# Attention groups of a decoder trunk: new order of the projections, rotation shared between ScalarE and VectorE

**Profiler page.** One profiled execution on the slowest core, in us unless ns is written; L12 is line 12 of the kernel. 1 busy time (PEld: TensorE's weight loads), 2 busy tenths in 40 slices (PEclk: granted clock), 3 DMA queues, 4 the chain that ended last, 5 costly groups with the idle time before them and its releaser, 6 DMA issues.

```text
span 1638.9 us, 24799 instructions
## 1 busy us (share of the span) xinstructions
PE 1589.3 (97%) x9354; PEld 1381.4 (84%) x9354; DVE 1322.9 (81%) x1209; ACT 1009.3 (62%) x845; POOL 88.6 (5%) x43
## 2 busy tenths in 40 slices
PE   6998999989999999999999999999999999999997
PEld 6996999979999897888888888888888888888886
DVE  5786554559889896798888888888988888988887
ACT  5564433343434444577777777777777777777775
POOL 0000000004122130000000000000000000000000
PEclk9999999989999999999999999999999999999999
DMA  7353555544153245799999999999999999999992
GB/s 281 118 190 131 197 188 180 210 161 193 65 205 128 103 155 198 300 358 371 382 380 370 389 372 368 394 362 371 392 359 370 405 365 369 386 376 374 409 361 101
DMA packets 66236, 466.35 MB, mean 285 GB/s; under 512 B 7408, under 2 KB 7664, under 8 KB 11152
## 3 DMA queue, kind: packets, MB, share of 16 engines
q1 hardware_dynamic: 64224, 458.80, 71.9%
q0 software_dynamic: 1968, 6.95, 1.7%
HBM read 459.43 MB, written 6.29 MB: 284 GB/s over the span
## 4 chain that ended last, share of the span: by engine, by line
PE 61%; issue 34%; POOL 4%; DVE 1%; ACT 0%; POOLq 0%; DVEq 0%
PE ps L559 19%; PE ps L560 19%; PE ps L561 19%; POOL arena L1742 4%; PE ps L872 1%; DVE split L1244 1%; PE ps L856 0%; PE ps L750 0%; PE ps L918 0%; DVE arena L1450 0%; PE ps L765 0%; PE ps L740 0%; ACT hn L939 0%; PE ps L813 0%; PE ps L837 0%
## 5 line engine op out<-in xcount | busy, mean ns | idle before, releaser
L1244 DVE TENSOR_TENSOR split<-raw,split 128x2048 fp32r<-128x2048 f32 x373 | 860.9, 2314 | 168.2 <-ACT split L954 163.0
L954 ACT CAST split<-raw 128x2048 fp32r<-128x2048 f32 x373 | 712.5, 1911 | 289.7 <-PE ps L561 288.6
L559 PE MATMUL ps<-split,frarena 128*128 128x512 f32 (+1 forms) x1656 | 632.1, 382 | 3.2 <-DVE frarena L1380 2.0
L560 PE MATMUL ps<-split,frarena 128*128 128x512 f32 (+1 forms) x1656 | 628.3, 379 | 0.0
L561 PE MATMUL ps<-split,frarena 128*128 128x512 f32 (+1 forms) x1656 | 626.5, 378 | 0.0
L559 PEld LDWEIGHTS ps<-split,frarena 128*128 128x128 f32 x1656 | 311.0, 188 | 63.6 <-DVE split L1244 3.9
L561 PEld LDWEIGHTS ps<-split,frarena 128*128 128x128 f32 x1656 | 311.1, 188 | 59.0
L560 PEld LDWEIGHTS ps<-split,frarena 128*128 128x128 f32 x1656 | 311.3, 188 | 56.6
L559 PE MATMUL ps<-hT,split 128*128 128x256 f32 x672 | 190.8, 284 | 7.9 <-DVE hT L1263 6.4
L561 PE MATMUL ps<-hT,split 128*128 128x256 f32 x672 | 189.3, 282 | 0.0
L560 PE MATMUL ps<-hT,split 128*128 128x256 f32 x672 | 189.3, 282 | 0.0
(11 more groups left out here) (210 smaller groups left out, 1209.8 us busy)
## 6 DMA issues: line engine op xcount, KB each, us to landing
raw<-in_moe_w_gate SPq DMA_DIRECT2D x96, 1024.0 KB, 6.6
raw<-in_moe_w_up SPq DMA_DIRECT2D x96, 1024.0 KB, 6.8
raw<-in_moe_w_down SPq DMA_DIRECT2D x88, 1024.0 KB, 6.9
raw<-in_w_kv SPq DMA_DIRECT2D x24, 1024.0 KB, 5.8
raw<-in_hgrn_w_in SPq DMA_DIRECT2D x16, 1024.0 KB, 6.2
cst<-in_moe_w_up SPq DMA_DIRECT2D x16, 1024.0 KB, 7.3
cst<-in_moe_w_down SPq DMA_DIRECT2D x16, 1024.0 KB, 5.6
raw<-in_dil_w_q SPq DMA_DIRECT2D x12, 1024.0 KB, 8.6
```

What stands on the lines that cost most here:

```text
L559: mm(out, stationary(0), moving(0), start=start, stop=False, **more)
L560: mm(out, stationary(0), moving(1), start=False, stop=False, **more)
L954: nc.scalar.copy(split[:, SPLIT_OF[n], 0, :], raw_of(n)).then_inc(hi_ready, 1)
L1244: v.tensor_tensor(split[:, s, 1, :], raw_of(n), split[:, s, 0, :].bitcast(F32), ALU.subtract).then_inc(split_ready, 1)
```

**Timings so far.**

- time, median of 3 (lowest to highest): 1637.88 us (1633.45 to 1638.71)
- profiled execution: time / span: 1640.71 us / 1638.9 us
- mean granted clock of TensorE: 0.992 of full speed
- busy: PE / VectorE / ScalarE / GpSimd: 97% / 81% / 62% / 5%
- TensorE waiting between 360 and 640 us, all lines: 12.9 us
- GpSimd's additions of the rotation (128x512): 20 of 3397 ns

**Reference program.**

```python
def rope(t, pos):
    half = t.shape[-1] // 2
    inv_freq = ROPE_THETA ** (-jnp.arange(half, dtype=jnp.float32) / half)
    ang = pos.astype(jnp.float32)[:, None] * inv_freq[None, :]
    cos = jnp.cos(ang)[None, :, None, :]
    sin = jnp.sin(ang)[None, :, None, :]
    tf = t.astype(jnp.float32)
    t1, t2 = tf[..., :half], tf[..., half:]
    return jnp.concatenate([t1 * cos - t2 * sin, t2 * cos + t1 * sin], axis=-1)
...
def shared_kv(h, kv_norm, w_kv, pos):
    B, S, _ = h.shape
    kv = (rms_norm(h, kv_norm) @ w_kv).reshape(B, S, 2, N_BRANCH, ATT_HEADS, ATT_HEAD_DIM)
    keys = [rope(kv[:, :, 0, i], pos) for i in range(N_BRANCH)]
    values = [kv[:, :, 1, i].astype(jnp.float32) for i in range(N_BRANCH)]
    return keys, values
...
def dilated_mixer(h, w_q, w_out, keys, values, pos):
    B, S, _ = h.shape
    q = (h @ w_q).reshape(B, S, N_BRANCH, ATT_HEADS, ATT_HEAD_DIM)
    outs, lses = [], []
    for i, (_, dil) in enumerate(DILATED_BRANCHES):
        o_i, lse_i = dilated_branch(rope(q[:, :, i], pos) * ATT_SCALE, keys[i], values[i], dil)
        outs.append(o_i)
        lses.append(lse_i)
    wts = jax.nn.softmax(jnp.stack(lses, axis=0), axis=0)
    o = jnp.sum(wts[..., None] * jnp.stack(outs, axis=0), axis=0)
    return o.reshape(B, S, D_MODEL).astype(h.dtype) @ w_out
```

**Patch.** All keys and queries are projected first, each into a bank of its own; the three value tiles follow at the end of the projections and between the parts of the attention. ScalarE copies the four quarters of a tile across partitions (`turn_halves`), after which VectorE does three operations of 128x512: times cosine, times sine in place, sum. The signs of the sine table are exchanged to match. GpSimd adds no more. `rot` has two buffers. `scores(2)` and `scores(3)` come before `values(0)` and `values(1)`. At the boundary from recurrence to dense mixer 8 and 5 products of the identity with itself are added around the transposes, at the one from dense mixer to attention 8 before them.

```diff
-ATT = [("k", 0), ("q", 0), ("k", 1), ("v", 0), ("q", 1), ("k", 2), ("q", 2), ("v", 1), ("v", 2)]
-V_BANKS = [2, 3, 0]
+ATT = [("k", 0), ("q", 0), ("k", 1), ("q", 1), ("k", 2), ("q", 2), ("v", 0), ("v", 1), ("v", 2)]
+KQ_BANKS = [0, 4, 5, 6, 7, 1]
+V_BANKS = [2, 0, 0]
...
-        rot = take(2, S)
-        prob = [take(2, NBR * P), gain[:, :, :].rearrange("p a b -> p (a b)")[:, 0:4 * NBR * P].rearrange("p (a b) -> p a b", a=2)]
+        flat_gain = gain[:, :, :].rearrange("p a b -> p (a b)")
+        rot = [take(2, S), flat_gain[:, 4 * NBR * P:4 * NBR * P + 2 * S].rearrange("p (a b) -> p a b", a=2)]
+        prob = [take(2, NBR * P), flat_gain[:, 0:4 * NBR * P].rearrange("p (a b) -> p a b", a=2)]
...
+            keep_busy(7, 8)
             transposed_norm(1)
+            keep_busy(0, 5)
...
+            keep_busy(7, 8)
             transposed_norm(2)
             pe.wait_ge(hT_ready[2], 4 * TT)
             def head_group(g, more):
 
 
-                kq = 1
-                for n in range(1, 8):
-                    kind, b = ATT[n]
-                    if kind == "v":
-                        token_major(V_BANKS[b], AT + n, hTkv, g, 9)
-                        continue
-                    if kq == 1:
-                        pe.wait_ge(o_evac, g * UNITS + 1)
-                    else:
-                        pe.wait_ge(kq_read, g * 6 + (kq - 1))
-                    feature_major(kq % 2, AT + n, hTkv if kind == "k" else hT, g, 9)
-                    kq += 1
+                feature_major(KQ_BANKS[1], AT + 1, hT, g, 9)
+                feature_major(KQ_BANKS[2], AT + 2, hTkv, g, 9)
+                feature_major(KQ_BANKS[3], AT + 3, hT, g, 9)
+                feature_major(KQ_BANKS[4], AT + 4, hTkv, g, 9)
+                pe.wait_ge(o_evac, g * UNITS + 1)
+                feature_major(KQ_BANKS[5], AT + 5, hT, g, 9)
+                token_major(V_BANKS[0], AT + 6, hTkv, g, 9)
 
                 def scores(u):
 
@@ -750,12 +751,16 @@
                             last = nc.tensor.transpose(score_bank(u, x, j * P, P), prob[qt][:, x, j * P:(j + 1) * P], ident)
                         last.then_inc(pT_ready, 1)
 
-                def values(u):
-
-                    pair, qt = unit(u)
+                def copied(u):
+
                     turned = (2, 3, 5, 6)[u]
                     pe.wait_ge(pT_dve, g * 6 + turned)
                     pe.wait_ge(pT_act, g * 6 + turned)
+
+                def values(u):
+
+                    pair, qt = unit(u)
+                    copied(u)
                     pe.wait_ge(o_evac, g * UNITS + (u + 1))
                     n = NBR * (qt + 1)
                     for j in range(n):
@@ -769,20 +774,23 @@
 
                 pe.wait_ge(rope_done, g * 6 + 6)
                 scores(0)
-                pe.wait_ge(va_copied, g * 3 + 2)
+                pe.wait_ge(va_copied, g * 3 + 1)
                 scores(1)
-                pe.wait_ge(kq_read, g * 6 + 5)
-                token_major(V_BANKS[2], AT + 8, hTkv, g, 9)
+                token_major(V_BANKS[1], AT + 7, hTkv, g, 9)
                 turn(0)
                 turn(1)
+                pe.wait_ge(va_copied, g * 3 + 2)
+                token_major(V_BANKS[2], AT + 8, hTkv, g, 9)
+                copied(0)
+                scores(2)
                 pe.wait_ge(va_copied, g * 3 + 3)
                 values(0)
-                scores(2)
-                values(1)
+                copied(1)
                 scores(3)
                 if more:
                     feature_major(0, AT + 9, hTkv, g, 9)
                 turn(2)
+                values(1)
                 turn(3)
                 values(2)
                 values(3)
...
+            def turn_halves(j, n, g=0, per=0):
+
+                used(n, g, per)
+                if j > 1:
+                    act.wait_ge(rope_done, g * 6 + (j - 1))
+                for q in range(4):
+                    x, y = 32 * q, 32 * (q ^ 1)
+                    last = nc.scalar.copy(rot[j % 2][y:y + 32], bank(KQ_BANKS[j]).rearrange("p (a b) -> p a b", a=2)[x:x + 32])
+                last.then_inc(kq_turned, 1)
+
             def head_group(g, more):
 
                 def exps(u):
@@ -1108,39 +1126,44 @@
                     nc.scalar.copy(mixedT[:, bass.ds(g * 2 + pair, 1), qt * P:(qt + 1) * P].rearrange("p x s -> p (x s)"),
                                    ps[:, 512 + u * P:512 + (u + 1) * P]).then_inc(o_evac, 1)
 
-                for n in range(2, 6):
-                    hi(AT + n, g, 9)
-                value_copy(0)
-                for n in range(6, 10):
-                    hi(AT + n, g, 9)
+                hi(AT + 2, g, 9)
+                for j in range(1, 6):
+                    hi(AT + j + 2, g, 9)
+                    turn_halves(j, AT + j, g, 9)
+                hi(AT + 8, g, 9)
                 if not more:
                     act.wait_ge(o_evac, (GROUPS - 1) * UNITS + 1)
                     for j in range(3):
                         mixedT_cast(2 * j, 2)
-                value_copy(1)
-                hi(AT + 10, g, 9)
+                value_copy(0)
                 exps(0)
                 exps(1)
-                value_copy(2)
+                hi(AT + 9, g, 9)
+                value_copy(1)
                 turned(0)
                 turned(1)
+                hi(AT + 10, g, 9)
+                value_copy(2)
+                exps(2)
                 output(0)
-                exps(2)
+                exps(3)
+                turned(2)
                 output(1)
-                exps(3)
                 if not more:
                     act.wait_ge(o_evac, (GROUPS - 1) * UNITS + 3)
                     mixedT_cast(6, 1)
-                turned(2)
                 turned(3)
                 output(2)
                 output(3)
+                if more:
+                    turn_halves(0, AT + 9, g, 9)
 
             def mixedT_cast(k, n):
 
                 nc.scalar.copy(hT[:, 0, k:k + n, :], mixedT[:, k:k + n, :]).then_inc(mixedT_hi[1], 1)
 
             act.sem_inc(o_evac, 1)
+            turn_halves(0, AT)
...
-                src = bank(j % 2).rearrange("p (a b) -> p a b", a=2)
+                src = bank(KQ_BANKS[j]).rearrange("p (a b) -> p a b", a=2)
                 used(n, g, per)
-                v.tensor_tensor(buf, src, two(cos), ALU.mult)
-                if j:
-                    dve.wait_ge(rope_done, g * 6 + j)
-                for q in range(4):
-                    a, b = 32 * q, 32 * (q ^ 1)
-                    last = v.tensor_tensor(rot[b:b + 32], src[a:a + 32], two(sin[a:a + 32, :]), ALU.mult)
-                last.then_inc(kq_read, 1)
-                if j == 5:
-                    dve.wait_ge(kq_read, g * 6 + 6)
-                    v.tensor_tensor(buf, buf, rot, ALU.add).then_inc(rope_done, 1)
+                at = g * 6 + (6 if per and j == 0 else j)
+                dve.wait_ge(kq_turned, at + 1)
+                v.tensor_tensor(buf, src, two(cos), ALU.mult).then_inc(kq_read, 1)
+                v.tensor_tensor(rot[j % 2], rot[j % 2], two(sin), ALU.mult).then_inc(rot_scaled, 1)
+                dve.wait_ge(rot_scaled, at + 1)
+                v.tensor_tensor(buf, buf, rot[j % 2], ALU.add).then_inc(rope_done, 1)
 
             def mixedT_rest(k, n, done):
 
@@ -1492,14 +1511,13 @@
                                       score_bank(u, x, first * P, n * P).rearrange("p (a b) -> p a b", a=n)).then_inc(pT_dve, 1)
 
                 lo(AT + 2, g, 9)
-                lo(AT + 3, g, 9)
                 rope(1, AT + 1, g, 9)
-                lo(AT + 4, g, 9)
-                rope(2, AT + 2, g, 9)
-                lo(AT + 5, g, 9)
-                for j, n in ((3, 4), (4, 5), (5, 6)):
-                    lo(AT + n + 2, g, 9)
-                    rope(j, AT + n, g, 9)
+                for j in range(2, 6):
+                    lo(AT + j + 1, g, 9)
+                    if j == 5:
+                        lo(AT + 7, g, 9)
+                    rope(j, AT + j, g, 9)
+                lo(AT + 8, g, 9)
                 if not more:
                     for j in range(3):
                         mixedT_rest(2 * j, 2, j + 1)
@@ -1514,9 +1532,9 @@
                 row_max(3)
                 normalise(2)
                 normalise(3)
+                lo(AT + 10, g, 9)
                 turned(2)
                 turned(3)
-                lo(AT + 10, g, 9)
                 if more:
                     rope(0, AT + 9, g, 9)
...
-            with pool.Fori(0, GROUPS) as g:
-                for j, (kind, b) in enumerate([x for x in ATT if x[0] != "v"][:-1]):
-                    buf = (kbuf if kind == "k" else qbuf)[b]
-                    pool.wait_ge(kq_read, g * 6 + (j + 1))
-                    nc.gpsimd.tensor_tensor(buf, buf, rot, ALU.add).then_inc(rope_done, 1)
```

More of the change, by code:

```diff
@@ L155, in constants @@
     put("cos", np.tile(np.cos(ang), (4, 1)))
-    put("sin", np.concatenate([np.sin(ang), -np.sin(ang)] * 2, 0))
+    put("sin", np.concatenate([-np.sin(ang), np.sin(ang)] * 2, 0))
```

(1 more changed line is left out.)

**Estimate beforehand.** TensorE was taken to set the attention's pace, with at most its 12.9 us of waits and the lowered clock after them to win. 1637.9 - 11 + 17.5 gave about 1644 us, 8 times in 10 between 1632 and 1654.

**After the run.** The edit hardly moved the run time (+0.50%).

| | before | changed |
|---|---|---|
| median (lowest to highest), 5 runs each | 1635.72 us (1633.24 to 1638.71) | 1643.71 us (1641.92 to 1644.97) |
| ratio to before, 95% interval | | 1.0050 (1.0040 to 1.0061) |
| profiled execution: time / span | 1640.71 / 1638.9 us | 1644.97 / 1643.1 us |
| busy: PE / VectorE / ScalarE / GpSimd | 97 / 81 / 62 / 5% | 97 / 78 / 65 / 1% |

The changed kernel is 8.0 us slower. Two engines got lighter (VectorE by 49 us, GpSimd by 68 us), ScalarE got 56 us more, and the time follows none of the three.

What follows compares the result with a forecast made beforehand.

Steps and rivals of the forecast that it cites:

- The loss: In the attention, VectorE's split of tile j+2 now stands behind the rotation of tile j: 17.5 us lost in four groups.
- The gain: TensorE's waits in the attention and a lowered clock after them, plus identity products: together about 11 us won.
- the sum: Whole kernel: 1637.9 us before, less 11 us won, plus 17.5 us lost, about 1644 us.
- a chain of 7.0 us: End of projection j to start of j+2: copies 2.1, three operations of 0.68, split 2.28, hand-overs about 0.5 us.
- 0.8 us lost per projection: Attention projections: each chain 1.55 us longer than a 5.45 us projection, two chains overlapping, so 0.8 us each.
- The scores' wait for the last rotation: Attention: TensorE's wait of 4.6 us is won, since a value projection now runs meanwhile.
- About 3.5 us of the waits around the values and at the groups' ends: Attention: about 3.5 us won of TensorE's waits for ScalarE and VectorE around the values; largest kind 1.9 us, output copies.
- 1.5 us from a clock of 0.62 behind the longest of those waits: Attention: the longest wait, 2.1 us, is followed by a granted clock of 0.62 over 4 us; about 1.5 us return.
- 1 to 2 us by the identity products before the attention: At the dense mixer's end: the identity products may give back 1 to 2 us.
- they help nothing on this chain: Attention: GpSimd no longer working and VectorE having less to do helps nothing on the chain of copies, rotation and split.

**Why the prediction was right.**

The forecast was 1644 us, range 1632 to 1654, with slower as the likeliest side; 1643.7 us was measured. The loss had the cause that was named. The gain had nearly the size that was named, but not all of its parts. That the two numbers agree to 0.3 us is luck in part: the sum started from 1637.9 us, the median of three runs, where the median of five is 1635.7 us. It forecast a net loss of 6.5 us, and 8.0 us was measured.

**Main cause, as forecast.** In the changed kernel VectorE splits the weights of tile j+2 only behind the rotation of tile j, and that rotation now waits for four copies by ScalarE. From the end of one projection to the start of the one after the next runs one chain: copies 2.35 us, rotation 1.94 us, split 2.29 us, 6.8 us with the hand-overs, against 5.45 us for a projection. With VectorE's split put ahead of the rotation inside the groups and nothing else altered, the kernel took 1630.7 us and not 1643.7 us: the order costs 13.1 us. With the first split of each group put ahead as well, ScalarE's part and VectorE's, it took 1624.5 us, another 6.2 us less. At that place the split stood behind the rotation before the change too, and its waits came to 0.5 us at most in all four groups; what is new there is the wait for the copies. The whole chain costs 19.2 us. With the order left and one copy in place of four, which leaves out the exchange of the halves, it took 1623.8 us. With the order alone put into the kernel before, that one lost about 6 us.

**The loss in numbers.** I forecast a chain of 7.0 us, 0.8 us lost per projection, about five projections in each of four groups, 17.5 us. Five times 0.8 us would be 4.0 us per group and 16 us; the sum had 4.4 us per group. The trace has 6.8 us for the chain; its copies were under-estimated (2.1, measured 2.35 us) and the hand-overs over-estimated (0.5, measured 0.2 us). Two rotations are 6.39 us apart where they were followed, 0.9 us more than a projection, at 20 places.

The measured loss, 19.2 us, is a tenth larger than forecast although the chain is shorter. By the forecast's own working a chain of 6.8 us loses (6.8 - 5.45) / 2 = 0.7 us per projection, 13.5 us at 20 places. That working took the projection between two chains at 5.45 us. Between two stops it takes 5.73 us (450.91 to 456.64) or 5.92 us (444.51 to 450.43) from its first start to its last modelled end. A stop costs more than its wait, and a chain taken too long stood in for that.

**The gain in numbers.** I forecast 11 us and 11.2 us was measured (1635.7 to 1624.5 us, with the split ahead everywhere). Two kinds of wait of the kernel before that are gone with the change, beside that of the scores:

```profile
PE ps L765 <- ACT arena L1101: 1.5, 7, 0.2
PE ps L559 <- ACT hn L1108: 1.5, 3, 0.5
```

The parts of the gain were:
- The scores' wait for the last rotation (4.6 us in one profile of before, 5.2 us in the other): gone, as forecast.
- About 3.5 us of the waits around the values and at the groups' ends: 1.5 us for the copies of the turned probabilities and 1.5 us before the first projection of a group are gone. The kind that I named as the largest, 1.9 us for the copies of the outputs, stayed at 1.9 us. The step was wrong in what goes and nearly right in how much.
- 1.5 us from a clock of 0.62 behind the longest of those waits: this step failed. In a second profile of the kernel before, the same wait was followed by full clock. The fall stood in one of two executions, and I took it for the kernel's.
- 1 to 2 us by the identity products before the attention: not shown. From the first transpose to the first projection it took 9.42 us with and without them, and 9.42 us also in both profiles of the kernel before, with the clock lowered at the transposes in one (0.64 and 0.51 over 351 to 355 us) and not in the other. They fill time in which TensorE waits for VectorE anyway. Without them at both boundaries the kernel took 1645.5 us, and the intervals of the two ratios overlap.
- In place of the last two: the attention's stretch (from its first projection to the last product with the values) shrank by 12.2 us from the second profile of before to the kernel with the split ahead everywhere (272.3 to 260.1 us), the listed waits by 9.1 us (13.7 to 4.6 us). Two things beside the listed waits can make the other 3 us: what each of 15 stops less costs on top of its wait, and 10 projections fewer at the wider of the two spacings that the last section shows, about 0.2 us each. The two were not separated.

So two terms of together 3 us were wrong, and a term of 3 us that I did not have made up for them. The sum of the gain was right in part by luck.

**What the lighter engines were worth.** VectorE lost 49 us of work and GpSimd 68 us, and the kernel got slower: that they help nothing on this chain was right. The Trainium skill, "Perfetto Trace Analysis", section "Optimization Strategy", says to look at the gaps on the engine that matters and to find which semaphore ends each. By that rule the 20 gaps on TensorE, all ended by the split, name the cause. To find the edit one also has to ask why VectorE, idle for 2.18 us just before with that split's inputs ready, did not make it: its list had a waiting instruction in front (the rotation, released at 446.63 us; the split had its `hi` at 442.15 us).

**A part of the time that lies outside the attention.** The expert stage, from the last of the transposes ahead of it to the end, took 976.7 and 976.9 us in the two profiles of before, 978.7 us in the changed kernel, 978.9 us in the kernel before with only its splits moved, 978.6 to 978.9 us in three others, and 980.3 us with the split ahead everywhere. Its work is the same in all. The granted clock over the first 16 us goes with it: 0.79 in both profiles of before, 0.60 to 0.64 in the five in between, 0.53 in the last. Three of these rows, the second profile of before, the changed kernel and the split ahead everywhere (the clock is the third number from the right):

```profile
654.50:670.50 16.00, 15.79 (x95) 14.72 (x94) 10.45 (x46) 5.79 (x9) 1.09 (x1) 0.79 0.73 278
664.40:680.40 16.00, 16.00 (x86) 15.49 (x85) 8.32 (x37) 5.14 (x8) 0.55 (x1) 0.62 0.68 263
642.40:658.40 16.00, 16.00 (x81) 15.73 (x80) 6.96 (x37) 5.15 (x8) 0.57 (x1) 0.53 0.69 263
```

An estimate from these rows, 16 us times the difference of the clocks, is 2.7 and 4.2 us; measured were 1.8 and 3.4 us. So about 2 us of the 8.0 us may lie here and not in the chain. The prediction had no term for it. Why the clock is lower there stays open, with one profile for each kernel but one.

**What to carry to other kernels.**

An engine that works its list in order makes a ready instruction wait behind one that isn't ready. So when work is moved to another engine, write down for each entry of the receiving and the giving list when its inputs are there, and keep what the bottleneck needs ahead of what it can spare. Add up the chain from the end of one unit of the bottleneck to the start of the unit that it gates: if it is longer than the units between them, every round pays, however idle the engines are. Before a wait or a fall of the clock becomes a term of a sum, see that a second execution has it too.

**What the runs showed of the hardware.**

**A stop of TensorE costs more than its listed wait.** Starts of single products around one stop in the changed kernel:

```profile
450.03 0.28 PE L563 MATMUL ps<-hT,split 128*128 128x256 f32 x1
450.15 0.28 PE L564 MATMUL ps<-hT,split 128*128 128x256 f32 x1
450.91 0.39 PE L562 MATMUL ps<-frarena,split 128*128 128x256 f32 x1 [0.48 <-DVE split L1267]
451.13 0.28 PE L563 MATMUL ps<-frarena,split 128*128 128x256 f32 x1
451.25 0.28 PE L564 MATMUL ps<-frarena,split 128*128 128x256 f32 x1
```

In the stream a matmul starts every 0.12 us. The one behind the stop starts 0.76 us after its forerunner, so 0.64 us is lost there where 0.48 us is listed (the modelled end of the forerunner, 0.28 us after its start, covers the difference). The next one comes 0.22 us later instead of 0.12 us. Together 0.74 us, which is 0.26 us over the listed wait. Over 20 stops the attention's stretch lost 20.8 us (280.9 - 260.1) against 13.2 us listed, 0.38 us a stop more. The spacing below gives most of the last 0.1 us.

**The same matmuls run at one of two spacings at the full granted clock.** Second and last matmul of two projections of the changed kernel, at a clock of 1.00 in both:

```profile
444.73 0.28 PE L563 MATMUL ps<-hT,split 128*128 128x256 f32 x1
450.15 0.28 PE L564 MATMUL ps<-hT,split 128*128 128x256 f32 x1
```

```profile
451.13 0.28 PE L563 MATMUL ps<-frarena,split 128*128 128x256 f32 x1
456.36 0.28 PE L564 MATMUL ps<-frarena,split 128*128 128x256 f32 x1
```

46 spacings take 5.42 us in the first and 5.23 us in the second: 0.1178 and 0.1137 us each. A projection of 48 matmuls keeps one of the two from its second matmul to its last, which makes 0.2 us between them. Of the 34 projections behind the first two of the attention, 16 had the wider spacing in the changed kernel, 8 with the split ahead everywhere, 8 with one copy in place of four, and 18 in the second profile of before. The 8 more in the changed kernel are 1.6 us, 0.08 us for each of its 20 stops. What decides which spacing a projection gets stays open.

**So a stage can run 2.6% slower in one execution.** At a granted clock of 1.00 in both, ten turns of the dense mixer's loop took 4.2 us more in the first profile of the kernel before than in its second. This is half of what the whole change moved, in a stage that the change doesn't touch. In the turn followed, its 96 matmuls of 256 columns came 0.1178 us apart in the first and 0.1135 us apart in the second, which is the 0.4 us per turn.
